# A hybrid decoder layer on one core: w_out by token tiles, LayerNorm and router one tile behind, other work moved at the start, in the mixture of experts and at the end

**Profiler page.** One profiled execution on the slowest core, in us unless ns is written; L12 is line 12 of the kernel. 1 busy time (PEld: TensorE's weight loads), 2 busy tenths in 40 slices (PEclk: granted clock), 3 DMA queues, 4 the chain that ended last, 5 costly groups with the idle time before them and its releaser, 6 DMA issues.

```text
span 1555.3 us, 24270 instructions
## 1 busy us (share of the span) xinstructions
PE 1415.2 (91%) x9730; PEld 682.8 (44%) x9730; DVE 517.0 (33%) x844; ACT 216.5 (14%) x528; POOL 160.2 (10%) x217
## 2 busy tenths in 40 slices
PE   7999999998999669999999998998999899899993
PEld 5887887886774333333223222322322232232221
DVE  1443567675521542222122122212212221221225
ACT  3334333233220100000000000000000000000000
POOL 0114454200300000000000000000000000000000
PEclk9999999999899759999999999999999999999997
DMA  8577999929659738999999999999999999999991
GB/s 264 163 248 253 331 331 320 309 81 307 253 198 397 249 126 358 417 417 418 418 416 419 419 416 418 419 417 417 418 418 416 418 418 417 417 418 418 416 416 76
DMA packets 164360, 539.16 MB, mean 347 GB/s; under 512 B 11004, under 2 KB 90204, under 8 KB 130708
## 3 DMA queue, kind: packets, MB, share of 16 engines
q1 hardware_dynamic: 123136, 501.55, 81.7%
q10 hardware_dynamic: 40036, 32.93, 7.2%
q0 software_dynamic: 1152, 4.20, 0.8%
HBM read 522.39 MB, written 60.43 MB: 375 GB/s over the span
## 4 chain that ended last, share of the span: by engine, by line
PE 41%; SPq 27%; DMA 23%; DVE 4%; issue 3%; ACT 1%; ACTq 0%; DVEq 0%
SPq L415 16%; PE psum L1514 15%; DMA wmx<-in_w_down_dram 13%; SPq L411 11%; DMA wmh<-in_w_down_dram 7%; PE psum L1878 5%; PE psum L1893 4%; PE psum L1679 3%; PE psum L1807 3%; DMA out_dram<-hs 1%; DMA keys<-in_cache_kv_w_dram 1%; PE psum L1866 1%; PE psum L1910 1%; PE psum L1827 1%; PE psum L1583 0%
## 5 line engine op out<-in xcount | busy, mean ns | idle before, releaser
L1878 PE MATMUL psum<-wnat,xst 128*32 128x512 f32 x2480 | 272.5, 593 | 1.4 <-DVE xst L1418 1.4
L1514 PE MATMUL psum<-xT,wraw 128*128 128x264 f32 x1184 | 271.0, 388 | 0.0
L1514 PEld LDWEIGHTS psum<-xT,wraw 128*128 128x128 f32 x1184 | 224.0, 191 | 41.9 <-issue 4.9
L1423 DVE STREAM_TRANSPOSE hturn<-psum 128x1024 f32<-128x1024 f32 x32 | 40.0, 1250 | 408.1 <-PE psum L1878 408.1
L1878 PEld LDWEIGHTS psum<-wnat,xst 128*32 128x32 f32 x2480 | 77.5, 110 | 173.5 <-issue 173.5
L1893 PE MATMUL psum<-wmx,hst 128*64 128x512 f32 x496 | 118.7, 603 | 32.0 <-DMA wmx<-in_w_down_dram 32.0
L1893 PE MATMUL psum<-wmh,hst 128*64 128x512 f32 x496 | 119.0, 602 | 29.7 <-DMA wmh<-in_w_down_dram 29.7
L1878 PE MATMUL psum<-wmh,xst 128*32 128x512 f32 x1056 | 119.2, 592 | 0.0
L568 POOL COPY gcol<-gm 128x3 f32 (+1 forms) x32 | 17.0, 532 | 856.8 <-DVE hb L1426 856.8
L945 ACT ACTIVATE sg<-hb 128x512 f32<-128x512 f32 x32 | 20.2, 630 | 546.6 <-DVE hb L1431 546.6
L1866 PE MATMUL psum<-x,oneh 128*32 128x256 f32 x1584 | 94.7, 388 | 1.4 <-DVE hturn L1423 1.4
(11 more groups left out here) (355 smaller groups left out, 1236.9 us busy)
## 6 DMA issues: line engine op xcount, KB each, us to landing
wnat<-in_w_gate_up_dram SPq DMA_DIRECT2D x155, 1024.0 KB, 20.3
wmh<-in_w_gate_up_dram SPq DMA_DIRECT2D x66, 1024.0 KB, 24.2
wmh<-in_w_down_dram SPq DMA_DIRECT2D x62, 1024.0 KB, 26.2
wmx<-in_w_down_dram SPq DMA_DIRECT2D x62, 1024.0 KB, 23.4
wraw<-in_w_in_dram SPq DMA_DIRECT2D x37, 1024.0 KB, 10.5
whm<-in_w_gate_up_dram SPq DMA_DIRECT2D x33, 1024.0 KB, 22.4
out_dram<-in_cache_kv_w_dram SPq DMA_DIRECT2D x32, 1023.5 KB, 7.2
out_dram<-hs ACTq DMA_DIRECT2D x8, 1024.0 KB, 12.5
```

The source lines that it names most:

```text
L1423: v.transpose(hturn[:, :], psum[:, 0:2, :].rearrange("p h c -> p (h c)")).then_inc(S("hidden_out"), 1)
L1514: last = mm(bank[6 + m % 2][:, 0:T], w[:, k, :], xT[:, k, :], start=(k == 0), stop=(k == KT - 1))
L1878: last = mm(bank[h][q * QW:(q + 1) * QW, :], xst[:, h, k, :], w[:, q, :, :, :], start=(k == 0), stop=(k == GU_CH - 1))
```

**Old kernel.**

| | us |
|---|---|
| time, median of 3 runs (lowest, highest) | 1559.11 (1558.76, 1561.84) |
| the profiled execution: its own time | 1557.02 |
| its span, first to last instruction | 1555.3 |
| PE busy | 1415.2 (91%) |
| DVE busy | 517.0 (33%) |
| ACT busy | 216.5 (14%) |
| POOL busy | 160.2 (10%) |

**Computes.**

```python
    mix, new_conv, h_new, new_kv = token_mixer(x, ...)       # ends with: return merged @ w_out, ...
    x1 = layer_norm(ALPHA * x + mix, ln1_g, ln1_b)
    x2 = layer_norm(ALPHA * x1 + moe_ffn(x1, w_router, b_router, w_gate_up, b_gate_up, w_down, b_down), ln2_g, ln2_b)

def moe_ffn(x, ...):
    logits = xt @ w_router + b_router                        # 32 experts
    top_val, top_idx = lax.top_k(logits, TOP_K)              # TOP_K = 4
    gates = jax.nn.softmax(top_val, axis=-1)
    # (token, expert) pairs are sorted by expert into blocks; for each block of expert e:
        h = xpad[tok_b] @ w_gate_up[e] + b_gate_up[e]        # 1024 x 2048 floats: 8 MB
        hmid = (clip(up) + 1.0) * (gate * sigmoid(1.702 * gate))
        out = (hmid @ w_down[e] + b_down[e]) * g_b           # 1024 x 1024 floats: 4 MB
    # outputs are summed back to their tokens
```

**Modification.** PE's start: the parameters are transposed ahead of the tokens, and `dt` is formed behind unit 0 (its further steps move back by a unit). SP: cache copies begin at u = 7 (all but u = 8), so that 29 pieces go with the units, 13 with the native weights and 6 remain ahead of chunk 12. `w_out` runs by token tiles: first the sample rows (eight columns of weights in four column groups of the array at once, 256 columns each), then tile 0, then tile 1; behind the third piece of tile 1 PE transposes tiles 2 and 0. LayerNorm is two fused operations on halves of a row; the router's logits are formed in four partial sums, copied out and folded by a matmul. Experts are picked for tiles 0 and 2, then for 1. Slots of all tiles come from four operations on a 128 x 96 tile, with constants that POOL has written before; the first block's one-hot rows come directly from them. The gates' transposes and the biases stand behind the first gather and the first `gate_up`, and the table of blocks is finished while those run. At the end the sample rows' sum comes first; DVE norms the prompt tiles by halves, SP issues each half; ACT and POOL norm the sample rows. The core of the diff, in the order SP, POOL, ACT, DVE, PE:

```diff
             for u in range(N_PROJ):
                 if u >= RING:
                     sp.wait_ge(S("tile_done"), 2 * (u - RING) + 2)
-                    if u > 14:
+                    if u != 8:
                         move_cache(next(pieces))
...
+            for t in range(2):
+                for half in range(2):
+                    cols = slice(512 * half, 512 * half + 512)
+                    sp.wait_ge(S("y_ready"), 2 * t + half + 1)
+                    sp.dma_start(y_prompt[0, t * P:(t + 1) * P, cols], x1[:, t, cols]).then_inc(S("y_out"), 16)
...
+            rows_ = x1[0:TS, 2, :]
+            pool.wait_ge(S("ysamp_ready"), 3)
+            pool.wait_ge(S("ln2_in"), 32)
+            g.tensor_tensor(rows_, yjunk[:, :], ysamp[:, :], ALU.add).then_inc(stage("ysum_ready"), 1)
+            pool.wait_ge(*reached("ynorm_ready"))
+            own.then(g.tensor_tensor(rows_, rows_, lnp[0:TS, 0, :], ALU.mult))
+            g.tensor_tensor(rows_, rows_, lnp[0:TS, 1, :], ALU.add).then_inc(stage("ysamp_done"), 1)
...
+            own.then(a.activation(yjunk[:, :], rows_, ACT.Copy, accum_out=s[:, 0:1]))
+            own.then(a.activation(s[:, 1:2], s[:, 0:1], ACT.Copy, scale=-1.0 / D))
+            own.then(a.activation(yjunk[:, :], rows_, ACT.Square, bias=s[:, 1:2], accum_out=s[:, 3:4]))
+            own.then(a.activation(s[:, 3:4], s[:, 3:4], ACT.Copy, scale=1.0 / D, bias=EPS))
+            a.activation(s[:, 4:5], s[:, 3:4], ACT.Sqrt).then_inc(stage("ystd_ready"), 1)
+            deviation(1, 4)
+            act.wait_ge(*reached("yrstd_ready"))
+            own.then(a.activation(s[:, 2:3], s[:, 1:2], ACT.Copy, scale=s[:, 5:6]))
+            a.activation(rows_, rows_, ACT.Identity, bias=s[:, 2:3], scale=s[:, 5:6]).then_inc(stage("ynorm_ready"), 1)
+            act.wait_ge(*reached("ysamp_done"))
+            act.dma_start(y_sample.rearrange("b s d -> (b s) d"), rows_).then_inc(S("ys_out"), 16)
...
+            def scaled_rows(t, nth, done):
...
+                for half in range(2):
...
+                    v.scalar_tensor_tensor(out=xs_, in0=xs_, scalar=st[:, 12:13], in1=lnp[0:r, 0, cols],
+                                           op0=ALU.subtract, op1=ALU.mult)
                 dve.wait_ge(S("std_done"), GROUPS + nth + 1)
                 own.then(v.reciprocal(st[:, 14:15], st[:, 14:15]))
-                own.then(v.tensor_scalar(xs_, xs_, st[:, 12:13], st[:, 14:15], ALU.subtract, ALU.mult))
-                own.then(v.tensor_tensor(xs_, xs_, scale[0:r], ALU.mult))
-                return v.tensor_tensor(xs_, xs_, shift[0:r], ALU.add)
+                for half in range(2):
...
+                    v.scalar_tensor_tensor(out=xs_, in0=xs_, scalar=st[:, 14:15], in1=lnp[0:r, 1, cols],
+                                           op0=ALU.mult, op1=ALU.add).then_inc(S(done), 1)
...
+            dve.wait_ge(*reached("logits0_psum"))
+            choose(0)
+            choose(2)
+            dve.wait_ge(*reached("logits1_psum"))
+            choose(1)
...
+            dve.wait_ge(*reached("rank_psum"))
+            own.then(v.tensor_tensor(above[:, :, :], bc(total.unsqueeze(1), [P, TOPK, NE]), limits[:, :, :], ALU.is_gt))
+            own.then(v.tensor_reduce(over_, above[:, :, :].rearrange("p m e -> p e m"), X, ALU.add))
+            own.then(v.tensor_tensor_scan(incl, ones_, over_, 0.0, ALU.mult, ALU.add))
+            own.then(v.tensor_tensor(delta, incl, over_, ALU.subtract))
...
+            v.tensor_tensor(slot[:, :, :], slot[:, :, :], mask[:, :, :], ALU.mult).then_inc(stage("slot_ready"), 1)
...
+            pe.wait_ge(*reached("ident_ready"))
             pe.wait_ge(S("rows_in"), 80)
-            pe.wait_ge(S("xT_done"), KT)
...
             for k in range(KT):
+                for q in range(NQ):
+                    last = mm(bank[4][QW * q:QW * q + TS, 0:256], gates[:, k, TP:T], w[k // 2][:, k % 2, 256 * q:256 * q + 256],
+                              start=(k == 0), stop=(k == KT - 1))
+            last.then_inc(S("mix_psum"), 1)
...
+                    if t == 1 and j == 2:
+                        pe.wait_ge(S("x1_rows"), 4)
+                        turn_rows(2, range(KT))
+                        turn_rows(0, range(KT))
...
             gather(0)
+            pe.wait_ge(*reached("gm_ready"))
+            for t in range(3):
+                r = P if t < 2 else TS
+                last = tr(bank[3][0:NE, t * P:t * P + r], gm[0:r, t, :], ident[0:r, 0:r])
+            last.then_inc(stage("gmT_psum"), 1)
             gate_up(0, 0, 0)
+            experts_bias()
+            pe.wait_ge(*reached("table_ready"))
...
             def combine(b, final):
                 pe.wait_ge(S("orow_ready"), b + 1)
+                if final:
+                    mm(bank[7][0:BLK, :], gsam[:, :], orow[:, :], start=False, stop=True).then_inc(S("sums_done"), 1)
```

More of the change, by code:

```diff
@@ L1298, in _, with statistics @@
                 v.tensor_tensor(ga, ga, gb, ALU.add).then_inc(S("merge_done"), 1)
-            def layer_norm(t, scale, shift, nth):
+            def statistics(t, nth):
                 r = P if t < 2 else TS
                 st = lnst[0:r, t, :]
-                xs_ = x1[0:r, t, :]
-                for half in range(2):
-                    last = v.bn_stats(st[:, 6 * half:6 * half + 6], xs_[:, 512 * half:512 * half + 512])
-                own.then(last)
                 own.then(v.bn_aggr(st[:, 12:14], st[:, 0:12]))
@@ L1326, in _ @@
                 own.then(last)
-                own.then(layer_norm(t, lnp[:, 0, :], lnp[:, 1, :], t))
-            v.tensor_copy(lnst[:, 0, 15:16], lnst[:, 0, 14:15]).then_inc(stage("x1_ready"), 1)
+                statistics(t, nth)
+                scaled_rows(t, nth, "x1_rows")
             dve.wait_ge(S("router_in"), 48)
-            dve.wait_ge(S("ecol_ready"), 3)
-            for z in (lg, ixf, gate, pick, mask, gsam):
-                last = v.memset(z[:], 0.0)
-            own.then(last)
@@ L1336, in _, with choose @@
[L1336 to L1340 removed]
+            dve.wait_ge(S("ecol_ready"), 7)
+            logits = (bank[5][:, P:P + NE], bank[3][:, 0:NE], bank[5][0:TS, P + NE:P + 2 * NE])
+            def choose(t):
                 r = P if t < 2 else TS
[L1342 removed]
+                own.then(v.tensor_tensor(lg[0:r, t, :], logits[t], br[0:r, :], ALU.add))
@@ L1345, in _ @@
                 own.then(v.tensor_copy(ixf[0:r, t, :], ix[0:r, t, :]))
-                own.then(v.tensor_scalar(gate[0:r, t, :], mx[0:r, t, 0:TOPK], mx[0:r, t, 0:1], None, ALU.subtract))
-                for j in range(TOPK):
-                    last = v.tensor_scalar(pick[0:r, t, j, :], ecol[0:r, :], ixf[0:r, t, j:j + 1], None, ALU.is_equal)
-                own.then(last)
-            v.tensor_reduce(mask[:, :, :], pick[:, :, :, :].rearrange("p t j e -> p t e j"), X, ALU.add).then_inc(stage("mask_ready"), 1)
@@ L1531, in _ @@
             unit(0)
+            pe.wait_ge(S("wdt_in"), 16)
+            for k in range(KT):
+                last = mm(bank[4][0:HEADS, 0:T], wdt[:, k, :], xT[:, k, :], start=(k == 0), stop=(k == KT - 1))
+            last.then_inc(stage("dt_raw"), 1)
             unit(1)
-            pe.wait_ge(S("params_ready"), 4)
-            pe.wait_ge(S("ones_ready"), 1)
+            conv_tails(0)
+            unit(2)
+            pe.wait_ge(*reached("ones_ready"))
             pe.wait_ge(S("dt_ready"), 4)
@@ new lines, in rank_of @@
+            def rank_of(at, m, s, first, final):
+                return mm(bank[6][:, at * NE:(at + 1) * NE], m[:, :], mask[:, s, :], start=first, stop=final)
+            pe.wait_ge(S("router_in"), 48)
+            pe.wait_ge(S("x1T_ready"), 2)
+            for t in (0, 2):
+                logits_part(t, 0)
+                last = logits_part(t, 1)
+            last.then_inc(stage("lpart0_psum"), 1)
+            pe.wait_ge(S("lpart_ready"), 1)
+            logits_sum(0)
+            logits_sum(2).then_inc(stage("logits0_psum"), 1)
@@ new lines, in _ @@
+            for i in range(2):
+                pe.wait_ge(S("x1_rows"), 5 + i)
+                turn_rows(1, range(4 * i, 4 * i + 4))
+            for i in range(2):
+                pe.wait_ge(S("x1T_ready"), 3 + i)
+                last = logits_part(1, i)
+            last.then_inc(stage("lpart1_psum"), 1)
+            pe.wait_ge(S("lpart_ready"), 2)
+            logits_sum(1).then_inc(stage("logits1_psum"), 1)
+            pe.wait_ge(S("ecol_ready"), 7)
+            pe.wait_ge(S("mask_made"), 2)
```

398 lines of the change are left out of this document (219 added, 179 removed).

**Effect.** Change in run time: -3.2%.

The changed kernel takes 1509.75 us (median of 4 runs, 1509.16 to 1510.29) where the kernel before takes 1558.93 beside it: a ratio of 0.968, with a 95% interval of 0.966 to 0.970. The profiled execution has a span of 1508.0, against 1555.3 before: 47.3 us less. The forecast was 1512, range 1500 to 1526, faster.

What follows compares the result with a forecast made beforehand. The prediction took DMA as the late bound, its end set by chunk 20's issue. Terms: 1557.0 + 7 - 51 + 3 - 6 = 1510 on the profiled execution, 2.1 below the median, so 1512; range 1500 to 1526.

Steps and rivals of the forecast that it cites:

- The bound: Late in the run DMA bounds the kernel, 30.13 us a block; chunk 20's issue starts the unbroken stream.
- A: The start: PE waits for the parameters before the tokens, and the delay should reach 475.74: +7 us.
- B: From 475.74, `w_out`, to the first `gate_up`: 106.7 us become 55.6, -51.
- The seven copies: Seven cache copies moved into the projection are hidden, as the ring runs six units ahead of PE: 0.
- The 24 of the text: Without that cover, seven copies at 3.4 us a MB hold up the projection: +24, 1536, chance 0.10.
- The rival in which the lower level lasts on into the first `gate_up`: PE's lower clock takes 10 us of the first `gate_up`: +5 to +10, 1517 to 1522, chance 0.15.
- PE at 2.4 GHz at the gather: Rival: no loss at the start, and the gather takes 2.7 us: 1503, chance 0.15.
- C: First `gate_up` to chunk 20: the biases now stand before the second gather, DMA idles 3 us: +3.
- The bound in which the biases still run at 1.2 GHz: Upper bound for the stretch from the first `gate_up` to chunk 20: +8.5.
- D: Behind the last chunk: ACT and POOL norm the sample rows, DVE the prompt tiles; end at 1549.0: -6.

Runs made afterwards that it cites:

- the control: The changed kernel itself, unedited, run again on the first chip beside the other runs: 1507.76 us, ratio 0.9696.
- the added matmuls: Changed kernel plus 17 PE matmuls of identity by zeros between `w_out` and the first gather: 1514.85 us, ratio 0.9735.
- the last experiment: Changed kernel with tokens first, `wdt` load last, five zero matmuls near 388 us, eight behind `w_out`, reciprocal one step earlier: 1500.24 us, ratio 0.9622.
- the three edits: Changed kernel with tokens first and `wdt` load last, 17 zero matmuls, and the sample rows' reciprocal one step earlier: 1509.1 us, ratio 0.9705.

**Why the prediction was right, step by step.**

**The bound.** Right. The block period stayed at 30.13 us, the end followed chunk 20's issue, and chunk 20 went out at 562.63 where 562.6 was forecast. That the two agree to 0.03 is luck: by the forecast's own terms (604.51 + 7 - 51 + 3) it is 563.5, and the misses of A and B, half a microsecond each, made up for that.

**A, +7.** Measured +6.5 at the second unit's end (47.31 - 40.8) and +6.45 at `w_out`'s start (482.19 - 475.74). The wait came as worked out (units from 27.43, 27.6 forecast), and PE's slow start fell on unit 0: a record takes 809 ns at first and 386 later, and the unit 8.88 where the next takes 7.32, 1.6 more (2.2 forecast). The granted clock reads 1.00 in this stretch, but its records begin only with the first rise, at 24.9 before and 30.5 here; that PE stood at the lower level until then is read from its pace. Undone, with the parameters' load earlier, 6.6 us came back. That nothing absorbs the delay holds for the mean; single executions move `w_out` by several microseconds. So the 6.45 is in part luck: in the control `w_out` began 3.25 us behind the kernel before.

**The seven copies, 0.** The projection stayed as it was: from the second unit's end to `w_out` 434.9 us before and after, and 436.2 with the copies late. Their place is worth 9.6 to 13.2 us. The 24 of the text was too much twice over: the step 7 x 3.4 took each piece for a MB, where the seven are 5.5 MB, and the late copies fit 2.6 us a MB (an estimate) better than 3.4.

**B, -51.** Measured 55.13 for 55.6. Sample rows 3.64 (3.6), `w_out` in all 32.9 (34.0), tile 1's norm 6.0 (6.0), the three picks 5.6 (5.2), the rest of the rank 2.0 (1.6), slots and one-hot to the gather at 531.79 (49.6 behind the start, 49.7 forecast), the gather 4.74 (5.1). What `w_out` gained on the forecast, the picks and the rank gave back. The rival in which the lower level lasts on into the first `gate_up` did not come: that took 13.94. The other, PE at 2.4 GHz at the gather, did not come either; it is what the added matmuls bring about, at a price that eats it.

**C, +3.** Between the two `gate_up`s 9.24 us (9.1), and chunk 20 gained 41.9 us where the first `gate_up` gained 45.1: +3.2. The forecast spoke of one idle gap of 3 us; there are two of about 2. That the place of the biases decides more than its few microseconds is shown by the run that moves them back: 14.5 us, of which the lower level ahead of the gather is 5.3. The bound in which the biases still run at 1.2 GHz came in part once, in the profile of the last experiment.

**D, -6.** Measured -5.4 from chunk 20's issue (945.4 against 950.8). The size was right; the text gave no make-up, and the move that it dwells on, the sample rows to ACT and GpSimd, brings 1 to 2 us of it. The other 3.8 lie, by the timeline with the rows back on DVE, in DVE's earlier begin (0.9), the prompt tiles' shorter norm (1.5) and the sample rows' shorter norm (1.4). What halves, fused passes and the order of the products each bring was not tried apart. The warning that DVE and GpSimd hinder each other came true in both: 3.49 against 1.41 on DVE, 2.60 and 2.66 against 2.36 on GpSimd. The Trainium skill, SBUF — State Buffer, Who interferes with whom, has a VectorE instruction with two SBUF inputs and a GpSimd instruction that reads SBUF exclude each other; the trace agrees for DVE's passes, whose 2.1 extra microseconds are most of one GpSimd pass.

**Sum.** 6.45 - 51.56 + 3.23 - 5.4 = -47.3, the difference of the spans; the forecast's terms give -47.

**What to carry to other kernels.**

Where a stream of loads is the bound and starts behind a chain of small steps, find the one issue that starts the unbroken part: here the rest of the run was the same within 2 us behind it in ten of thirteen profiles, while PE's busy share, 91 to 93% in all of them and before, told nothing of the time. Work that must be done anyway (copies, biases, norms) is placed by what lies idle there, and by the clock at which it will run: the same biases took 10.9 us in one place and 5.6 in the other (7.7 in one profile). When a wait heads a chain, look for other work of the same engine that can stand in front of it; the tokens covered the parameters' landing at no cost.

**What had not been expected of the hardware.**

The stretch behind PE's wait near 388 us differs from execution to execution: the granted clock read 1.00 from 400 to 420 us in one profile and 0.66 and 0.83 in another of a kernel alike there, and a lead of 5.7 us was gone behind it. A wait is not needed for a fall: in two profiles the level dropped to 0.50 while PE had been busy without a pause for some 15 us (near 402 with the three edits, near 547 with all at once). Differences of a few microseconds between single profiles are therefore no evidence here; medians of five and the distance from `w_out`'s start were needed.

Multiplying zeros held PE at the higher level as other work does: with 17 such matmuls ahead of it the gather took 2.80 us instead of 4.74.
